# Gated DeltaNet layer, 8 cores: q from column tiles of 64 and 32 tokens, z by pairs of 512-column tiles, and the first kv tiles in another order

## What was changed

The tokens that q is needed for are 64 own ones and 3 before them. Before, each 512-column half of q was computed for 128 tokens. Now `("q", 0)` computes all 1024 columns for the own 64 tokens, one half in array columns 0 to 63 and the other in 64 to 127, and `("q", 1)` all 1024 columns for 32 tokens ahead of them, in four array columns groups of 32 with 256 columns each. The norm factor of those 32 tokens takes four more small matmuls. z had four items of 8 x 2 matmuls of 256 columns, one weight tile each; it has two items of 8 x 2 matmuls of 512 columns, each over two weight tiles, with z's columns put in another order on the host.

The order of TensorE's work before group 0 changes: the squares come right behind the matmuls of the gates, all of kv tile 2 comes ahead of q, and the keys are turned behind one of q's eight steps. `h_own` is made on ScalarE and not on VectorE. The turned decays are stored by ScalarE's own queue as soon as they are made, and their load goes ahead of the loads of group 1's weights. On VectorE the first key convolution is divided around the gates' sums, and the tiles of v leave their banks behind it. The fill plan of group 0 has two items a half where it had three.

```diff
@@ -73,7 +73,7 @@
 HALVES = 2 * NL
 HB = P // 2
 ORDER = [f"half{n}" for n in range(HALVES)] + [f"window{n}" for n in range(5)]
-FILL_FIRST = dict(zip(ORDER, [2] + [3] * 13 + [2, 2, 2, 4, 99]))
+FILL_FIRST = dict(zip(ORDER, [3, 3] + [2] * 12 + [2, 2, 2, 4, 99]))
 FILL = dict(zip(ORDER, [1] * 14 + [2, 0, 2, 3, 99]))
 FILL_LAST = dict(zip(ORDER, [1, 0] * NL + [0, 0, 1, 0, 0]))
 
...
@@ -89,7 +89,7 @@
     values = [("kv", (g + 1, u), k) for u in range(1, TILES_GROUP) for k in range(KD)]
     if g == 0:
         turns = [("qt", c, 0) for c in range(2)]
-        return turns + key + [("z", n, k) for n in range(NZ) for k in range(KD)] + values
+        return turns + key + [("z", n, k) for n in range(NZ // 2) for k in range(KD)] + values
     if g < GROUPS - 1:
         return key + values
     return [("out", 0, h) for h in range(sum(FILL_LAST.values()))]
...
@@ -97,7 +97,7 @@
 
 def stream_order():
 
-    tiles = [("kv", (0, 0)), ("kv", (0, 1)), ("q", 0), ("kv", (0, 2)), ("q", 1)]
+    tiles = [("kv", (0, 0)), ("kv", (0, 1)), ("kv", (0, 2)), ("q", 0), ("q", 1)]
     for g in range(GROUPS):
         for kind, tile, _ in fill_items(g):
             if (kind, tile) not in tiles:
...
-SOON, LATER = 5, 8
+GATES_AFTER, SUMS_AFTER = 3, 6
+KEYS_AFTER = 1
 Y_CUT = COLS * 5 // 8
-Q_SUMS, Q_TURN = 3, 4
+PRIOR = 32
+PRIOR_COLS = 2 * P
 X_TILES = (1, 1, 2, 2, 2)
...
+        rs_col = sb("rs_col", [P, NT + 2])
         rs_own = rs_col[:, NT:NT + 1]
+        rs_prior = rs_col[:, NT + 1:NT + 2]
...
             load_wide(1, 1)
-            load_kv(1)
-
+
+            sp.wait_ge(rows_out, 16)
+            load_rows(0)
+            load_kv_tile(1, 0)
             for n in range(NZ):
                 s = (n + 2) % SLOTS
                 if n == 0:
-
-                    sp.wait_ge(gc_rows_made, 1)
-                    sp.dma_start(decay_rows, gc_rows[:, :]).then_inc(rows_out, 16)
-                    sp.wait_ge(rows_out, 16)
-                    load_rows(0)
                     sp.wait_ge(squares_in_bank, 1)
                 elif n == 1:
                     sp.wait_ge(x_squared, KD)
                     sp.wait_ge(h_own_ready, KD)
+                    sp.wait_ge(h_lo_ready, KD)
                 else:
-                    sp.wait_ge(big_used, n - 1)
+                    sp.wait_ge(big_used, 2)
                 load_wide(s, 2 + n)
+                if n == 1:
+                    load_kv_tile(1, 1)
+                    load_kv_tile(1, 2)
             load_kv(2)
 
             for n in range(NZ):
...
@@ -706,10 +710,19 @@
                 st = STREAM.index(("q", c))
                 if k == 0:
                     stream_free(st)
-                    pe.wait_ge(big_in[c], 16)
                     pe.wait_ge(h_own_ready, KD)
-                mm = nc.tensor.matmul(bank[stream_bank(st)][:, :], h_own[:, k, :], big[c][:, k, :],
-                                      start=(k == 0), stop=(k == KD - 1))
+                    for s in range(2):
+                        pe.wait_ge(big_in[s], 16)
+                if c == 0:
+                    for s in range(2):
+                        mm = nc.tensor.matmul(bank[stream_bank(st)][s * OWN:(s + 1) * OWN, :], h_own[:, k, P - OWN:P],
+                                              big[s][:, k, :], start=(k == 0), stop=(k == KD - 1))
+                else:
+                    for n in range(P // PRIOR):
+                        columns_n = slice(n % 2 * PRIOR_COLS, (n % 2 + 1) * PRIOR_COLS)
+                        mm = nc.tensor.matmul(bank[stream_bank(st)][n * PRIOR:(n + 1) * PRIOR, 0:PRIOR_COLS],
+                                              h_own[:, k, P - OWN - PRIOR:P - OWN], big[n // 2][:, k, columns_n],
+                                              start=(k == 0), stop=(k == KD - 1))
                 if k == KD - 1:
                     mm.then_inc(big_used, 1)
 
@@ -718,23 +731,23 @@
                 st = STREAM.index(("qt", c))
                 stream_free(st)
                 evacuated(pe, STREAM.index(("q", c)))
-                for j in range(HALF):
+                for j in range(HALF if c == 0 else PRIOR_COLS // P):
                     f = HALF * c + j
                     mm = nc.tensor.transpose(b4[stream_bank(st)][:, j, :], qtok[:, f * P:(f + 1) * P], ident)
                 mm.then_inc(qt_done, 1)
 
             def project_z(n, k):
 
-                st, s = STREAM.index(("z", n)), (n + 2) % SLOTS
+                st, first = STREAM.index(("z", n)), 2 * (1 - n)
                 if k == 0:
                     stream_free(st)
-                    pe.wait_ge(big_in[s], 16 if n < 2 else 32)
-                heads = big[s][:, k, :].rearrange("p (g a i) -> p g a i", a=2, i=P)
-                for a in range(2):
-                    mm = nc.tensor.matmul(bank[stream_bank(st)][a * OWN:(a + 1) * OWN, 0:2 * P], h_own[:, k, P - OWN:P],
-                                          heads[:, :, a, :], start=(k == 0), stop=(k == KD - 1))
+                    for a in range(2):
+                        pe.wait_ge(big_in[first + a], (16, 32)[n])
+                for a in range(2):
+                    mm = nc.tensor.matmul(bank[stream_bank(st)][a * OWN:(a + 1) * OWN, :], h_own[:, k, P - OWN:P],
+                                          big[first + a][:, k, :], start=(k == 0), stop=(k == KD - 1))
                 if k == KD - 1:
-                    mm.then_inc(big_used, 1)
+                    mm.then_inc(big_used, 2)
 
             def project_out(h):
 
...
-            for k in range(SOON):
-                project_kv(0, 1, k)
-
             pe.wait_ge(squares_added, KD - 1)
             pe.wait_ge(ones_set, 1)
             nc.tensor.matmul(bank[4][:, :], ones[:, :], xsq[:, 0, :], start=True, stop=True)
             for t in range(NT):
                 nc.tensor.matmul(bank[3][:, t:t + 1], xsq[:, 0, t * P:(t + 1) * P], ones[:, 0:1], start=True, stop=True)
             for n in range(2):
-                mm = nc.tensor.matmul(bank[3][n * OWN:(n + 1) * OWN, NT:NT + 1], xsq[:, 0, T - OWN:T], ones[:, 0:1], start=True, stop=True)
+                nc.tensor.matmul(bank[3][n * OWN:(n + 1) * OWN, NT:NT + 1], xsq[:, 0, T - OWN:T], ones[:, 0:1], start=True, stop=True)
+            for n in range(P // PRIOR):
+                mm = nc.tensor.matmul(bank[3][n * PRIOR:(n + 1) * PRIOR, NT + 1:NT + 2], xsq[:, 0, T - OWN - PRIOR:T - OWN],
+                                      ones[:, 0:1], start=True, stop=True)
             mm.then_inc(squares_in_bank, 1)
 
-            for k in range(SOON, LATER):
+            for k in range(GATES_AFTER):
                 project_kv(0, 1, k)
 
             pe.wait_ge(bat_copied, 1)
@@ -799,11 +812,9 @@
             for t in range(NT):
                 mm = nc.tensor.matmul(b4[4][:, t, 0:GATE_COLS], bat[:, t * P:(t + 1) * P], sum_parts[0:2 * GATE_COLS, :], start=True, stop=True)
             mm.then_inc(ba_turned, 1)
-            for k in range(LATER, KD):
+
+            for k in range(GATES_AFTER, SUMS_AFTER):
                 project_kv(0, 1, k)
-
-            for k in range(Q_SUMS):
-                project_q(0, k)
 
             pe.wait_ge(ident_in, 16)
             pe.wait_ge(gate_dve, 6)
@@ -811,21 +822,20 @@
             nc.tensor.matmul(bank[5][:, 0:HEADS * NT], cst[:, INCL, :], gall, start=True, stop=True)
             nc.tensor.matmul(bank[5][:, HEADS * NT:2 * HEADS * NT], ones[:, :], gall,
                              start=True, stop=True).then_inc(sums_in_bank, 1)
-            for k in range(Q_SUMS, Q_TURN):
-                project_q(0, k)
-            pe.wait_ge(ident_in, 16)
+            for k in range(SUMS_AFTER, KD):
+                project_kv(0, 1, k)
             pe.wait_ge(gate_dve, 9)
             nc.tensor.transpose(bank[5][0:HEADS * NT, P:2 * P], gates[:, K_GC, :, :].rearrange("p h t -> p (h t)"),
                                 ident).then_inc(gc_turned, 1)
-            for k in range(Q_TURN, KD):
+            for k in range(KD):
+                project_kv(0, 2, k)
+            for k in range(KEYS_AFTER):
                 project_q(0, k)
-            for k in range(HALF):
-                project_kv(0, 2, k)
             pe.wait_ge(gc_rows_made, 1)
             turn_keys(0)
             key_products(0)
-            for k in range(HALF, KD):
-                project_kv(0, 2, k)
+            for k in range(KEYS_AFTER, KD):
+                project_q(0, k)
             for k in range(KD):
                 project_q(1, k)
 
...
                 nc.scalar.activation(xsq[:, k, :], xt[:, k, :], ACT.Square).then_inc(x_squared, 1)
+            for k in range(KD):
+                nc.scalar.activation(h_own[:, k, :], xt[:, k, T - P:T], ACT.Copy, scale=mixw[:, k:k + 1]).then_inc(h_own_ready, 1)
             act.wait_ge(ba_in_bank, 1)
             nc.scalar.copy(bat[:, :], bank[5][0:2 * GATE_COLS, :]).then_inc(bat_copied, 1)
...
```

(87 more changed lines are left out.)

## The computation

```python
def gdn_mixer(h, w_in, conv_w, a_log, dt_bias, norm_w, w_out):
    proj = h @ w_in                       # 1024 -> 4096 (q, k, v) + 2048 (z) + 32 (b, a)
    ...
    qkv = jax.nn.silu(causal_depthwise_conv(qkv, conv_w))   # width 4
    q = qkv[..., :GDN_KEY_DIM].reshape(B, T, GDN_QK_HEADS, GDN_HEAD_DIM)
    ...
    g = -jnp.exp(a_log) * jax.nn.softplus(a + dt_bias)
    o = gated_delta_rule_chunked(q, k, v, g, beta)
    o = o * lax.rsqrt(jnp.mean(o * o, axis=-1, keepdims=True) + EPS) * norm_w
    o = o * jax.nn.silu(z.reshape(B, T, GDN_V_HEADS, GDN_HEAD_DIM))
    return o.reshape(B, T, GDN_VAL_DIM) @ w_out

def reference(...):
    h = rmsnorm(x, mix_norm_w)
    x = x + gdn_mixer(h, ...)
    h = rmsnorm(x, ffn_norm_w)
    x = x + swiglu(h, ffn_w_gate, ffn_w_up, ffn_w_down)
    return rmsnorm(x, final_norm_w)
```

## Baseline

| | |
|---|---|
| time, median of 3 runs | 475.48 us (474.47 to 476.3) |
| the profiled execution's own time | 479.81 us |
| its span (slowest core, core 5) | 478.0 us |
| spans of the other cores | 470.7 to 473.7 us |
| mean granted TensorE clock, core 5 | 0.988 |
| the same, other cores | 0.997 to 1.000 |
| TensorE matmuls busy (PE) | 457.4 us, 96% |
| VectorE (DVE), ScalarE (ACT), GpSimd (POOL) busy | 305.9, 256.1, 146.5 us |
| chain that ended last, share of PE | 87% |

### One profiled run, no edit

How to read it: one execution, slowest core, us unless ns; L and a number is a source line. 1 busy time by engine, 2 the same in 40 slices (tenths; PEclk the granted TensorE clock), 3 DMA queues, 4 the chain that set the end, 5 groups by cost and what they waited for, 6 DMA issues and landing times.

```text
span 478.0 us, 7800 instructions; the slowest of 8 cores (470.7 to 478.0 us)
## 1 busy us (share of the span) xinstructions
PE 457.4 (96%) x2887; PEld 344.6 (72%) x2887; DVE 305.9 (64%) x630; ACT 256.1 (54%) x647; POOL 146.5 (31%) x139
## 2 busy tenths in 40 slices
PE   2899997999999999999999999999999999999996
PEld 1566775688888888898899888889887675233432
DVE  2967779345987895987788689698767743100000
ACT  4526349462586478468548836954975652021111
POOL 2535009013653363184247228316400200000000
PEclk9999999599999999999999999999999999999999
DMA  7997994981211121111112111001407959999980
GB/s 212 316 329 254 341 300 169 328 295 63 94 46 45 44 90 45 39 51 45 45 45 89 46 44 45 1 1 45 175 2 228 322 213 310 326 330 342 345 333 22
DMA packets 10484, 76.70 MB, mean 160 GB/s; under 512 B 1168, under 2 KB 1616, under 8 KB 6992
## 3 DMA queue, kind: packets, MB, share of 16 engines
q1 hardware_dynamic: 10448, 76.22, 47.5%
HBM read 75.92 MB, written 0.29 MB: 159 GB/s over the span
## 4 chain that ended last, share of the span: by engine, by line
PE 87%; DVE 5%; DMA 2%; issue 2%; POOL 1%; SPq 1%; ACT 1%; DVEq 0%; ACTq 0%
PE bank L699 27%; PE bank L944 9%; PE bank L1085 8%; PE bank L933 8%; PE bank L1106 4%; PE bank L749 3%; PE bank L971 3%; PE bank L711 3%; DMA wraw<-in_kv_tiles 2%; PE bank L858 2%; PE bank L865 2%; PE bank L837 2%; DVE va L1479 2%; PE bank L734 2%; DVE qacc L1538 2%
## 5 line engine op out<-in xcount | busy, mean ns | idle before, releaser
L1286 ACT CAST yr<-bank 128x512 fp32r<-128x512 f32 (+1 forms) x192 | 89.5, 519 | 81.9 <-PE bank L944 81.8
L699 PE MATMUL bank<-h_hi,wlo 128*128 128x512 f32 x192 | 86.8, 452 | 10.9 <-DVE wlo L1400 9.0
L1618 DVE TENSOR_TENSOR pmat<-bank,cst 128x512 fp32r<-128x512 f32 (+1 forms) x112 | 72.1, 645 | 10.4 <-PE bank L944 7.5
L699 PE MATMUL bank<-h_hi,whi 128*128 128x512 f32 x192 | 76.1, 396 | 0.0
L699 PE MATMUL bank<-h_lo,whi 128*128 128x512 f32 x192 | 75.5, 393 | 0.0
L660 POOL CAST whi<-wraw 128x512 fp32r<-128x512 f32 x47 | 38.3, 815 | 113.2 <-PE bank L699 92.2
L933 PEld LDWEIGHTS bank<-pmat,yr 128*128 128x128 f32 x384 | 55.4, 192 | 22.1 <-DVE pmat L1618 12.2
L662 POOL TENSOR_TENSOR wlo<-wraw,whi 128x512 fp32r<-128x512 f32 x47 | 65.6, 1395 | 3.8
L944 PE MATMUL bank<-yr,pmat 128*128 128x256 f32 (+1 forms) x384 | 64.5, 291 | 0.0
L933 PE MATMUL bank<-pmat,yr 128*128 128x128 f32 x384 | 57.7, 273 | 3.5 <-DVE pmat L1618 3.4
L944 PEld LDWEIGHTS bank<-yr,pmat 128*128 128x128 f32 x384 | 52.3, 194 | 0.0
(11 more groups left out here) (219 smaller groups left out, 767.4 us busy)
## 6 DMA issues: line engine op xcount, KB each, us to landing
big<-in_wide_tiles SPq DMA_DIRECT2D x6, 2048.0 KB, 16.9
wraw<-in_kv_tiles SPq DMA_DIRECT2D x23, 512.0 KB, 3.5
late<-in_ffn_tiles SPq DMA_DIRECT2D x5, 2048.0 KB, 15.8
big<-in_out_tiles SPq DMA_DIRECT2D x4, 2048.0 KB, 11.6
big<-in_ffn_tiles SPq DMA_DIRECT2D x4, 2048.0 KB, 17.0
late<-in_down_tiles SPq DMA_DIRECT2D x3, 2048.0 KB, 21.4
dcmat<-decay_rows SPq DMA_DIRECT2D x8, 512.0 KB, 3.9
last<-in_ffn_tiles SPq DMA_DIRECT2D x2, 2048.0 KB, 18.6
```

What stands on the lines that cost most here:

```text
L699: mm = nc.tensor.matmul(bank[stream_bank(st)][:, :], w[m % RING][:, k % HALF, :], r[:, k, :], start=(k == 0 and j == 0), stop=(k == KD - 1 ...
L1286: op = nc.scalar.copy(yr[:, a, 2 * hf:2 * hf + 2, lo_half:hi_half, :], pair[:, :, lo_half:hi_half, :])
L1618: nc.vector.tensor_tensor(pmat[:, a, :, 0:cut], b4[a][:, :, 0:cut], over_tiles(LEVEL0 + i)[:, :, 0:cut], ALU.mult).then_inc(pm_done, 1)
```

## Timing with the edit

Slower: a run takes 0.9% more time than it did.

The changed kernel takes 479.48 us (median of 4 runs, 478.9 to 483.06) where the kernel before takes 474.98 us on the same chip. The ratio is 1.009, with a 95% interval from 1.0047 to 1.0134: slower by 0.9%, where faster by 1% was forecast.

What follows compares the result with a forecast made beforehand. The prediction took TensorE to bound the kernel. Savings of 2.9 us from q and 1.9 from z, less a cost of 0.3, sum to 4.5 us, giving 470.5 us, range 465.5 to 475.5.

Steps and rivals of the forecast that it cites:

- the forecast gain: TensorE's matmuls for q and z: 4.5 us less in sum, with the time falling to 470.5 us.
- moving them forward buys nothing: Moved squares, gates and decay rows lie beside a busy TensorE, so their new place was given no gain.
- must not starve: Condition on the moved squares, gates and decay rows: they must not leave TensorE without work; no cost was put on it.
- 2.9 from q: q's matmuls: 14.5 us before, then 7.1 us for own tokens and 4.5 for the 32 before, saving 2.9 us.
- 1.9 from z: z's matmuls: 128 instructions at 16.1 us become 64 at 0.22 us each, 14.2 us, saving 1.9 us.
- 0.3 us given back: Two transposes less and four small matmuls more nearly cancel, at a cost of 0.3 us.
- q's narrow strips: q for the 32 tokens before: 64 instructions of 256 columns, estimated at 0.07 us each, 4.5 us.
- I expect no long new wait: Behind the key products, 10.7 us of q's work gives time to make the decays and the first matrix.
- what leaves TensorE leaves the time: TensorE was taken as the bound, so its saved 4.5 us would shorten the time if no new wait opens.
- The prediction's other side: Slow q strips (8 us, not 4.5), and longer z items or late weights opening a wait: no gain or 478 us; slower 0.10.

## Looking back

### Why the prediction was wrong, and where it was right

**The main cause.** The changed kernel is slower by 0.9% (479.48 us for 474.98) because TensorE, with less to do, now runs into the stream of loads, which the change doesn't shorten and on two cores delays by 5 us. The change takes 4.5 us of matmuls out of the first 90 us and moves no byte less. The kernel works through eight groups of heads, 0 to 7, and in each inverts a matrix in a chain of 14 halves. On six of eight cores TensorE reached the chain of group 0 2.1 to 4.7 us earlier, but on these cores the decay rows of group 1 (its decays, loaded from DRAM) landed at 73.7 to 77.1 us, where the kernel before had them at 72.5 to 75.8. ScalarE, in program order, stood behind them, and TensorE behind ScalarE. All eight cores have that wait ahead of the chain's eighth half, of 0.6 to 3.2 us; before, TensorE's waits for ScalarE there were at most 0.4 us each (one core waited 2.6 us for VectorE).

The new order of loads makes it worse where anything is late. It puts all weights of group 1 behind the round trip of the first decay rows through DRAM, a time in which the DMA engines have nothing else to do. On the slowest core, where TensorE had waited 2.0 us for the squares ahead of that trip, they stood idle for 10.4 us between 30 and 42 us, where it was 4.3 us before; on the six cores that didn't wait for the squares it was 4.3 to 7.7 us. The rows of group 1 landed at 79.4 us and not at 74.5, ScalarE stood 4.77 us behind them, and TensorE 3.20 us.

The test is in the order of loads. With the old order the kernel took 476.53 us where the one before took 476.55 on the same chip (ratio 0.9994, 0.9963 to 1.0024), although it kept the new place of the squares. With the squares later in both of two kernels, moving the one load of these rows ahead of a weight tile of z took the time from 478.88 to 476.42 us. Moved alone, that load gave a ratio of 0.9988 over six executions, but a median of 477.91 us over all ten. So the order of loads makes the loss. It does not make the forecast gain come back, for with the rows early TensorE waited for z's weights instead, 1.93 us on one core and up to 3.17 us in the kernel that had the squares later too. What is saved at the front of a stage whose loads end late is turned into waiting further back.

**Some of these waits bring a low clock, and the slowest core counts.** On the slowest core the granted clock was 0.72 (between the levels of 1.2 and 2.4 GHz) in the 12 us from 84 us, around and behind its wait of 3.20 us, which is some 3.4 us more (12 x 0.28). In the changed kernel 3.5 of 8 cores in an execution, on average over four, had a mean clock below 0.994; in the kernel before it was 0.1 in 27 executions on one chip and 0.3 in 16 on another. With the squares three steps later it was 4.2, with the old order of loads 1.1. The spans say the same: cores at a clock of 0.997 or more end at 469.6 us (median) with the change and at 471.6 without it, but the slowest core ends at 477.6 and at 474.5. The change makes a good core 2 us faster and the worst one 3 us slower, and the metric is the worst one. The 27 executions were not taken beside those of the changed kernel, and the kernel before itself came out at 474.98, 476.55 and 476.69 us in three sessions, so these differences are good to one or two microseconds.

**The second exposure: the squares.** TensorE needs the squares of x, summed by VectorE, for the norm. The prediction said that moving them forward buys nothing and that they "must not starve" TensorE, and then took it as done. They stood behind five weight steps (3.5 us), which hid VectorE's adds. With these gone, six adds that took 3.69 us on six of the eight cores took 6.73 and 6.31 us on the other two, and TensorE waited 1.7 and 2.0 us for them. On these two cores the clock was 0.86 over the next 12 us, the decays were stored at 36.2 and 36.0 us where the other six did it at 32.6 to 34.3, and the rows of group 1 were the latest (79.0 and 79.4 us). With the squares three steps later this wait was gone, but the time was still 0.6% above the kernel before (ratio 1.0063), as the rows were late on every core (76.2 to 79.0 us). So the squares are a part of the loss on some cores, the slowest one among them, because the new order of loads hangs on them; with the old order they cost nothing against the kernel before, though two cores waited 2.1 and 2.5 us for them. How much of the loss was theirs wasn't measured by itself. With a 2 MB tile of z's weights loaded in the idle time, so that the wait for ScalarE was gone, a wait of 2.9 us for them was enough to make a core with no other long wait the slowest.

**The sum came out right, and in part by luck.** Forecast were 4.5 us of matmuls less: 2.9 from q, 1.9 from z, and 0.3 us given back. Measured: q 14.5 to 11.0 us (3.5 less), z 16.5 to 15.5 us (1.0 less), and transposes and small matmuls about cancel. q's narrow strips were priced too high (4.5 us for 3.7), z's saving too (1.9 us for 1.0), and these errors offset each other. q's four strips of 32 tokens take 3.7 us for 64 instructions of 256 columns, 0.058 us each, where the full-width ones took 0.227 for as many columns; the halves of 64 tokens take 0.228 us for 512 columns against 0.453. By the Trainium skill, TensorEngine Tiling (Array Packing), Theoretical Speedup, tiles give up to 2 times where the small dimension is at most 64 and up to 4 times at 32; the trace agrees, with 2.0 and 3.9. z came out lower since between the steps of the chain an instruction of 512 columns takes 0.24 us (15.5 / 64) and not the 0.22 of the long runs in the SwiGLU block. The one core whose waits stayed under 0.7 us behind the first weights ended 4.1 us earlier (471.8 to 467.7), close to the sum. With the load of group 1's rows moved ahead, one of ten executions had all cores at 467.4 to 469.3 us and took 471.12 us, near the 470.5 that was forecast.

**The step that failed** is "I expect no long new wait", and with it "what leaves TensorE leaves the time". The prediction checked that the decays of group 0 had enough work to hide behind (they had: on no core of the changed kernel did TensorE wait for them). It did not ask when the loads end, and put waits for them at nothing; measured were 0.6 to 3.2 us on all eight cores. The trace of the kernel before would have told it: there the DMA engines are nearly full from 6 us to 72 us (0.99 from 60 to 72 us on core 6) but for the gap around the decay rows, the rows of group 1 are in at 72.5 to 75.8 us, and ScalarE took them up 0.3 to 2.2 us later on all eight cores. Such a stage has two limits within about 2 us of each other, and taking 4.5 us from one of them couldn't show in full. The prediction's other side did name it, a late weight that opens a wait with a low clock behind it, and 478 us, 1.5 us from what was measured; slower was given a chance of 0.10.

**Why the gap can't simply be filled.** The store of the decay rows is on ScalarE's own queue, but with 2.5 MB more ahead of it, on SyncE's queue, it took up to 8.2 us and not 1.8 until the load behind it could be issued, and with 3 MB and the squares later TensorE waited 2.6 to 4.1 us for the first chain and the kernel took 480.77 us. The Trainium skill, DMA: Bandwidth & Descriptors, Issuing engines are not separate DMA queues, says that transfers of all issuing engines run on the same 16 DMA engines and interleave. By that rule a queue of its own doesn't take the store off the engines that carry the weights, and these runs agree, with 8.2 us for 1.8.

**What stays open.** No kernel had both the stream and the squares out of the way without a new wait elsewhere, so the full 4.5 us is seen on one core and nearly in one execution, and not in a kernel's median. The changed kernel wasn't run again beside the experiments. Why a wait of 2 to 3 us ahead of the eighth half brings a low clock on one core and not on another (core 4 waited 2.7 us and kept its clock) was not settled, nor was why the adds of the squares are slow on some cores.

### What to carry to other kernels

Before taking work from the busiest engine, look up when the loads of that stage end: where the DMA engines are full through it, with one wait in their queue, the engine has a second limit, and it is the order and the gaps of the queue that have to be mended first. Follow a wait back through program order, as the engine named may only be standing behind a load of something that it needs later. And where the slowest of several cores counts, a margin that hides a varying step (here 3.5 us of matmuls ahead of the squares) can be worth more than the place of that step in the mean.

### What the runs showed of the hardware that was not expected

- A store of 32 KB took 1.8 to 2.7 us from issue to the dependent load on the eight cores of the changed kernel, with the DMA engines nearly idle; 4.9 to 5.9 us on five cores of the kernel with the old order of loads, with weights under way on the same queue; and 6.6 to 8.2 and 7.3 to 8.5 us from another engine's queue with 2.5 MB more (on the four cores that stored before 34.5 us) and with 3 MB more ahead.
- VectorE's six adds of 128 x 512 fp32 and GpSimd's cast of a weight tile ran side by side, and one of the two was long on every core. In the changed kernel the adds took 3.69 or 3.70 us on six cores, and the cast 2.91 to 5.02 us; on cores 0 and 6 the adds took 6.73 and 6.31 us, and the cast 0.96 and 1.11 us. (A cast with nothing beside it on VectorE's squares took 0.61 us.) Which of them starts first doesn't decide it: the cast began ahead of the adds on core 1 (15.58 and 16.43 us, adds fast) as on core 6 (15.68 and 16.99 us, adds slow), and behind them on core 0 (16.94 and 16.74 us, adds slow). In the kernel before the adds were fast on all eight cores.
- With no long wait but one of 2.9 us, core 2 of the kernel that loads a wide tile ahead of the decay rows was granted 0.50 from 24 to 36 us, and core 1 of the same execution, with the same wait, 0.86; core 4 of the changed kernel was granted 1.00 from 84 to 96 us behind a wait of 2.7 us.
